# One weight tensor of 128 long rows in place of eight tensors of contiguous tiles

**Profile.** One profiled execution on the slowest core, in us unless ns is written; L12 is line 12 of the kernel. 1 busy time (PEld: TensorE's weight loads), 2 busy tenths in 40 slices (PEclk: granted clock), 3 DMA queues, 4 the chain that ended last, 5 costly groups with the idle time before them and its releaser, 6 DMA issues.

```text
span 538.6 us, 4186 instructions; the slowest of 8 cores (534.5 to 538.6 us)
## 1 busy us (share of the span) xinstructions
PE 411.7 (76%) x1824; PEld 151.8 (28%) x1824; DVE 35.6 (7%) x115; ACT 32.4 (6%) x81; POOL 25.7 (5%) x47
## 2 busy tenths in 40 slices
PE   5799989976878796777878777656767677577684
PEld 1343435422222351322312222212223122122131
DVE  2001323104000000000000000000000000000003
ACT  0000223200010000000000000000000000000010
POOL 6830000000000000000000000000000000000000
PEclk9999999988887888877787889899888988998799
DMA  8999999999999999999999999999999999999992
GB/s 238 327 335 340 333 347 338 336 341 341 341 331 350 341 341 344 339 349 346 338 343 348 347 343 341 347 344 342 339 349 329 348 341 344 327 352 339 346 327 76
DMA packets 13273, 178.66 MB, mean 332 GB/s; under 512 B 1476, under 2 KB 1732, under 8 KB 2376
## 3 DMA queue, kind: packets, MB, share of 16 engines
q1 hardware_dynamic: 13104, 178.32, 97.1%
q10 hardware_dynamic: 152, 0.08, 0.1%
HBM read 177.87 MB, written 0.52 MB: 331 GB/s over the span
## 4 chain that ended last, share of the span: by engine, by line
DMA 98%; PE 1%; DVE 1%; issue 0%; SPq 0%; DVEq 0%
DMA raw<-in_w_gu 50%; DMA raw<-in_w_dn 23%; DMA raw<-in_w_out 9%; DMA raw<-in_w_q 9%; DMA raw<-in_w_kv 4%; DMA raw<-in_w_end 2%; PE ps L622 1%; DVE y_row L556 0%; DVE y_row L545 0%; DVEq L134 0%; SPq L285 0%; SPq L273 0%; PE ps L687 0%; SPq L272 0%; SPq L283 0%
## 5 line engine op out<-in xcount | busy, mean ns | idle before, releaser
L600 PE MATMUL ps<-raw,x1t 128*64 128x512 f32 x704 | 195.6, 707 | 71.8 <-DMA raw<-in_w_gu 71.0
L600 PEld LDWEIGHTS ps<-raw,x1t 128*64 128x64 f32 x704 | 56.6, 157 | 201.9 <-issue 115.1
L610 PE MATMUL ps<-raw,hm 128*64 128x384 f32 (+2 forms) x480 | 85.7, 506 | 28.3 <-DMA raw<-in_w_dn 28.3
L610 PEld LDWEIGHTS ps<-raw,hm 128*64 128x64 f32 x480 | 35.6, 149 | 84.8 <-issue 69.1
L610 PE MATMUL ps<-raw,o_cols 128*64 128x512 f32 x128 | 31.9, 629 | 4.6 <-DMA raw<-in_w_out 4.6
L531 DVE TENSOR_TENSOR hm<-sg,ps 128x256 f32<-128x256 f32 x11 | 4.6, 421 | 377.7 <-ACT sg L395 377.7
L600 PE MATMUL ps<-raw,head 128*64 128x512 f32 x128 | 29.4, 599 | 0.0
L388 ACT ACTIVATE gu_rows<-ps 128x512 f32<-128x512 f32 x11 | 6.6, 597 | 332.7 <-PE ps L600 332.7
L328 POOL TENSOR_TENSOR y_row<-y_row,ln 128x384 f32<-128x384 f32 x1 | 1.0, 992 | 502.2 <-ACT y_row L420 502.2
L323 POOL TENSOR_SCALAR bias<-head 64x192 f32<-64x192 f32 x32 | 21.9, 684 | 5.7 <-DMA head<-in_head 3.2
L585 PE MATMUL ps<-raw 128*128 128x512 f32 x32 | 17.1, 684 | 5.5 <-DMA raw<-in_w_kv 5.5
(11 more groups left out here) (76 smaller groups left out, 112.0 us busy)
## 6 DMA issues: line engine op xcount, KB each, us to landing
raw<-in_w_gu SPq DMA_DIRECT2D x44, 2048.0 KB, 24.6
raw<-in_w_dn SPq DMA_DIRECT2D x20, 2048.0 KB, 24.6
raw<-in_w_q SPq DMA_DIRECT2D x8, 2048.0 KB, 25.1
raw<-in_w_out SPq DMA_DIRECT2D x8, 2048.0 KB, 24.7
raw<-in_w_kv SPq DMA_DIRECT2D x2, 2048.0 KB, 18.1
raw<-in_w_end SPq DMA_DIRECT2D x2, 1024.0 KB, 11.4
raw<-in_w_end SPq DMA_DIRECT2D x2, 768.0 KB, 18.3
raw<-in_x_halo SPq DMA_DIRECT2D x1, 1024.0 KB, 9.0
```

Source lines behind the costliest of these rows:

```text
L600: step = nc.tensor.matmul(ps[half(h), bank, :], lhs(piece.part, b), slot[:, columns(2 * b + h)], start=first, stop=last)
L610: step = nc.tensor.matmul(ps[half(h), bank, 0:width], lhs, slot[:, cols], start=first, stop=last)
```

**Old kernel.**

| what | value |
|---|---|
| median of 2 runs | 540.13 us (539.73 to 540.53) |
| profiled execution | 540.73 us |
| its span on the slowest core, 7 | 538.6 us |
| spans of the eight cores | 534.5 to 538.6 us |
| TensorE busy | 411.7 us (76%) |
| the DMA queue of the loads, share of 16 engines | 97.1% |

**Reference program.**

```python
y = swa_sink_attention(x, a_w_in, a_sinks, a_w_out)
x = layer_norm(ALPHA * x + y, ln_g[0], ln_b[0])
x = layer_norm(ALPHA * x + swiglu_ffn(x, ffn_w_gate_up, ffn_w_down), ln_g[1], ln_b[1])
```

**Modification.** All weights go into one tensor, `w_rows`, of 128 rows. Row p holds, load after load in the order of the stream, all that partition p gets. `AT` is the running sum of the loads' columns, and load n is the slice of columns `AT[n]` to `AT[n + 1]` of all 128 rows. There are 344,064 columns of weights, and 1,024 columns of zeros (`ROW_GAP`) at the end of each row that nothing reads, so that a row is 345,088 columns or 1,380,352 bytes long, which is 337 times 4,096. The loads, their sizes, slots, waits and destinations, and all work of the compute engines, stay as they are. The inputs become four where they were eleven.

```diff
--- before.py
+++ after.py
@@ -21,6 +21,8 @@
 HALO = WINDOW
 MASKED = 1.0e30
 BANK = 512
+
+ROW_GAP = 1024
 PIECE_COLS = 4 * BANK
 
 
@@ -70,12 +72,12 @@
     return loads
 
 
-def trunk_rows(nc, head_rows, x_halo, ln2_in, w_kv, w_q, w_out, w_gu, w_dn, w_end0, w_end1, w_end2, out):
+def trunk_rows(nc, head_rows, x_halo, ln2_in, w_rows, ff_chunks, out):
     T = out.shape[0] // 2
     D = 2 * out.shape[1]
     KD = D // P
     KEYS = HALO + T
-    FF_CHUNKS = w_dn.shape[0] // 2 + 1
+    FF_CHUNKS = ff_chunks
     PAIRS = GQA // 2
     SCALE = HEAD_DIM ** -0.5
     SLOPE = [2.0 ** (-8.0 * (h + 1) / N_HEADS) for h in range(N_HEADS)]
@@ -112,24 +114,16 @@
     ATT_BANKS = ((0, 1), (2, 3), (4, 6), (5, 7))
     SPREADS = 4
 
-    def source(load):
-        piece = STREAM[load.first]
-        if piece.kind == "kv":
-            both = w_kv[piece.part // 2]
-        elif piece.kind == "q":
-            both = w_q[(8 * piece.chunk + piece.part) // 2]
-        elif piece.kind == "o":
-            both = w_out[(4 * piece.chunk + piece.part) // 2]
-        elif piece.kind == "gu":
-            both = w_gu[(8 * piece.chunk + piece.part) // 2]
-        elif piece.kind == "d":
-            both = w_dn[(4 * piece.chunk + piece.part) // 2]
-        else:
-            both = (w_end0, w_end1, w_end2)[piece.chunk][piece.part]
-        return both[:, :]
-
     def cols_of(load):
         return sum(STREAM[load.first + b].cols for b in range(load.count))
+
+    AT = [0]
+    for load in LOADS:
+        AT.append(AT[-1] + cols_of(load))
+
+    def source(n):
+
+        return w_rows[:, AT[n]:AT[n + 1]]
 
     with ExitStack() as ctx:
         def sb(name, shape, dt=F32, scope=ctx):
@@ -282,7 +276,7 @@
                     ahead = n - IN_FLIGHT
                     sp.wait_ge(raw_in[ahead % SLOTS], 16 * (ahead // SLOTS + 1))
                 at, cols = load.slot * PIECE_COLS, cols_of(load)
-                sp.dma_start(ring[:, at:at + cols], source(load)).then_inc(raw_in[n % SLOTS], 16)
+                sp.dma_start(ring[:, at:at + cols], source(n)).then_inc(raw_in[n % SLOTS], 16)
 
             for made, n in enumerate((1, 0)):
                 sp.wait_ge(out_made, made + 1)
@@ -792,10 +786,6 @@
     KD = D // P
     Q_DIM = N_HEADS * HEAD_DIM
 
-    def two_a_row(pieces):
-        return np.ascontiguousarray(pieces.reshape(-1, 2, P, PIECE_COLS).transpose(0, 2, 1, 3))\
-            .reshape(-1, P, 2 * PIECE_COLS)
-
     def columns_of(rows):
         return np.ascontiguousarray(rows.T.reshape(KD, P, rows.shape[0]).transpose(1, 0, 2))
 
@@ -819,13 +809,22 @@
         "w_dn": w_dn[:last].reshape(-1, P, PIECE_COLS),
         "ln2": np.concatenate([np.asarray(inputs[n])[0, 1].reshape(2, D // 2) for n in ("ln_g", "ln_b")]),
     }
-    for name in ("w_kv", "w_q", "w_out", "w_gu", "w_dn"):
-        shared[name] = two_a_row(shared[name])
     for n, (_, at, width) in enumerate(SEGMENTS):
 
         end = np.ascontiguousarray(w_dn[last:].reshape(4 // END_BLOCKS[n], END_BLOCKS[n], P, 2, D // 2)
                                    [..., at:at + width].transpose(0, 2, 1, 3, 4)).reshape(-1, P, 2 * END_BLOCKS[n] * width)
         shared[f"w_end{n}"] = end
+    stream = weight_stream(ff_chunks)
+    of_kind = {"kv": ("w_kv", 4), "q": ("w_q", 8), "o": ("w_out", 4), "gu": ("w_gu", 8), "d": ("w_dn", 4)}
+    rows = []
+    for piece in stream:
+        if piece.kind == "e":
+            rows.append(shared[f"w_end{piece.chunk}"][piece.part])
+        else:
+            name, parts = of_kind[piece.kind]
+            rows.append(shared[name][parts * piece.chunk + piece.part])
+    rows.append(np.zeros((P, ROW_GAP), np.float32))
+    shared = {"ln2": shared["ln2"], "w_rows": np.concatenate(rows, axis=1)}
     sinks = np.repeat(np.asarray(inputs["a_sinks"])[0].reshape(-1, 2).T, T, axis=0)
     ln1 = np.stack([np.asarray(inputs[n])[0, 0].reshape(2, KD // 2, P).transpose(2, 1, 0) for n in ("ln_g", "ln_b")],
                    axis=1).reshape(P, 2 * KD)
@@ -844,10 +843,10 @@
         })
 
     nc = bacc.Bacc("TRN2", target_bir_lowering=False, num_devices=1)
-    order = ["head", "x_halo", "ln2", "w_kv", "w_q", "w_out", "w_gu", "w_dn", "w_end0", "w_end1", "w_end2"]
+    order = ["head", "x_halo", "ln2", "w_rows"]
     args = [nc.dram_tensor(f"in_{n}", maps[0][n].shape, F32, kind="ExternalInput").ap() for n in order]
     result = nc.dram_tensor("out_rows", (2 * T, D // 2), F32, kind="ExternalOutput").ap()
-    trunk_rows(nc, *args, result)
+    trunk_rows(nc, *args, ff_chunks, result)
     run = run_bass_kernel_spmd(nc, [{f"in_{n}": m[n] for n in order} for m in maps], core_ids=list(range(N_CORES)))
 
     rows = [run.results[core]["out_rows"] for core in range(N_CORES)]
```

**Forecast.** A memory-side limit, flat 341 GB/s, bounds the kernel. Start 2.11, first transfer 21.35, 20 links 495.85, end 9.59, tail 9.70 and 2.13 outside the span make 540.7 us; the median is 0.6 lower, so 540.0, range 524 to 563.

**Effect.** Run time went down by 1.0%.

The changed kernel takes 535.91 us, median of 11 runs (534.92 to 537.09), against 541.4 us for the kernel before, median of 10 runs beside them. The ratio is 0.990, 95% interval 0.9886 to 0.9914: 5.5 us or 1.0% less. That is inside the 2% that the prediction counts as no change, but the interval leaves out 1, so the difference is real.

The account below looks back on a forecast made before the run.

Parts of the forecast that it names:

- the forecast of no change: Whole kernel: time stays within 2%, 529 to 551 us, predicted 540.0; chance 0.58 together with (d).
- links: Load stream: one 2 MB load issued when the load four ahead landed, standing for four loads; forecast 24.5 to 25.0 us.
- slices: The profile's 40 time slices with their DMA rates; the forecast expected them to stay at 341 GB/s.
- What bounds the kernel: Load stream: a chain 98% DMA, at a flat 341 GB/s, taken as a limit on the memory side or close to one.
- (d): Load stream: the limit is in the engines or on the SBUF side, so nothing changes; 540 us, 0.58 with the forecast.
- the three slices: 31st, 35th and 13th slices, where cores 6 and 7 dip and rise together, read as a sign of shared memory.
- Bytes and packets stay: Loads' queue: each 16 KB row stays its own packet, so bytes and the 13,104 packets are unchanged; 0 us.
- I take 0: Load addresses: new row distances cost 0 us, since the rate was the same across tensors and 16 KB rows seem long enough.
- Rival (a): Load addresses: odd multiples of 4 KB between rows avoid collisions, every link as the best; 523 to 524 us, chance 0.18.
- Rival (b): Load addresses: scattered rows cost, the worst slice's rate held throughout; 22.6 us more, about 563 us, chance 0.18.
- Rival (c): Load addresses: rows about a megabyte apart put concurrent reads on few memory parts; 110 us more, about 650 us, chance 0.06.
- What would show it: Signs in the profile after: link times, slice rates, packet count, `w_used` waits; forecast wrong if mean link moves over 0.5 us.

Follow-up runs that it names:

- e1: Against the kernel before: all weights in one flat tensor, each load still one contiguous 2 MB block, rows 16 KB apart; 551.52 us, ratio 1.0006.
- e3: The changed kernel without its 1,024 columns of zeros, rows 21 x 64 KB apart; 544.86 us, ratio 0.988 to the kernel before.
- e2: As e1, with 4 KB of zeros behind each row, rows 20 KB apart; 545.52 us, ratio 0.9896 to the kernel before.
- e4: The changed kernel with rows exactly 2 MB (2,097,152 bytes) apart; 1194.02 us, 2.17 times the kernel before.
- e12: The changed kernel with rows 2 MB and 4 KB apart; 578.85 us, ratio 1.0467 to the kernel before.
- e11: As e7 but 32 loads sharing a block, rows 512 KB apart, then 320 KB; 579.22 us, ratio 1.0473 to the kernel before.
- e7: Against the kernel before: one tensor, four loads sharing a block, rows 64 KB apart, no padding; 535.72 us, ratio 0.9893.
- e8: Against the kernel before: one tensor, one load a block, 256 bytes of zeros behind each row; 537.86 us, ratio 0.993.
- e10: Against the kernel before: one tensor, one load a block, each row overlapping the next by 256 bytes, other weights arriving; 549.83 us, ratio 0.995.
- e9: As e1, but each row of a 2 MB load read without its last 16 bytes; 552.54 us, ratio 1.0003 to the kernel before.

**Why the prediction was right or wrong.**

The measured ratio of 0.990 lies within the forecast of no change over 2%, and 535.9 us in the range. The forecast held because the effect is small between these two layouts, not because its reason for 0 was right; that part was luck. By its own signs it missed narrowly: links of 24.42 to 24.46 us instead of 24.5 to 25.0, slices around 345 instead of 341.

*What bounds the kernel*: right as to the place. The same instructions in the same order with other addresses changed the time and the rate, over the whole stream, and the spans of the eight cores went from 534.5 to 538.6 us down to 530.8 to 533.5. That rules out (d), a limit that doesn't depend on where the memory is read, for the last per cent, and for 2.17 times all the more. But 341 GB/s wasn't the limit itself, as 345 were reached. Of the three slices that were to show that cores 6 and 7 share something, two do: in the 31st and the 35th they have 327 to 329 and the other six 338 to 346. The 13th doesn't: there all eight cores are high, 343 to 352.

*Bytes and packets stay*: right, 13,104 packets and 178.32 MB in both pages.

*"I take 0"*: wrong, the term was -5.5 us. The step that failed is the argument for it: "the rate is the same whether the loads come from one tensor or alternate between two", and "a row of 16 KB ... seems long enough for the memory not to mind where the next begins". e1 confirms the first half, and it says nothing about the second. Every load of 2 MB in the earlier trace rows had rows exactly 16 KB apart, so the rows that I compared didn't vary the one thing which the change varies. The memory does mind: 16 KB between starts costs 1% against 20, 48 or 64 KB.

*Rival (a), the new distances help*: right in kind, wrong in size and in its explanation. It was priced at 16 to 17 us, and 5.5 came, a third. The links went from 24.79 to 24.42 us on core 7, and not to 23.97. "Every link as the best one" was too much: all slices rose by some 3 GB/s, and the spread between good and weak ones is nearly as wide as before. And it doesn't take odd multiples of 4 KB, as 64 KB and 21 x 64 KB do the same.

*Rival (b), scattered rows cost*: fell. Reads of 16 KB that stand alone 1.38 MB apart (the change, e3) are as fast as rows 20 KB apart in one block (e2).

*Rival (c), rows may collide*: it exists, but not at this row length. I priced it at 650 us with a megabyte or so between rows; at 1.38 MB nothing of it is seen, with the padding (337 x 4 KB) or without (e3); at 512 KB the kernel takes 4.7% longer than before, at 2 MB 2.17 times as long, far more than I had allowed. The Trainium skill, "DMA: Bandwidth & Descriptors", latency and other measured facts, has copies between HBM tensors slow down at row pitches that are large powers of two, 207 GB/s at 512 KiB and 164 at 2 MiB, and 4 KiB of padding on a pitch of 4 MiB bring the full rate back. The direction agrees with e4 and e12. But in these loads on 8 cores the rate at 2 MB is 157 GB/s where the layout of before gives 336 (e1), 512 KB is already slow (312 GB/s in e11), and 4 KB on top of 2 MB restore most and not all. The same section of the Trainium skill also advises to lay tiles out contiguously. That is the layout of before, which here is 1% from the best. Where the Trainium skill and these runs differ, the runs decide for such loads.

*What would show it*: I wrote that a wait on `w_used` in the chain would mean that I had misread the change. The chain of core 6 has such a wait in it, and so has that of core 4 before the change, so the sign was badly chosen: it tells nothing of the change. The other sign, links that move by more than 0.5 us, did not come; they moved by 0.25 to 0.37.

What is open: why starts at these spacings cost time. That they share a part of the memory is a guess; no run looked inside. Open too is what the 345 GB/s are that the changed kernel reaches (e2 and e3, on another chip, have 339 to 341). The Trainium skill, "HBM Reference", specifications, puts a core's share at about 358 GB/s with both cores of a pair streaming. 345 is 96% of that. No run here had one core of a pair idle, so it was not shown that this is the shared memory's ceiling.

**What to carry to other kernels.**

When a stream of loads from memory is the limit, the spacing of the rows within one load is a term of its own: try two or three spacings of the same bytes before anything is tuned around the rate, and keep away from 512 KB and 2 MB between rows. One tensor with a row for each partition is as good as blocks of four loads or 4 KB of padding; what makes it safe is its row length, which grows with the model, so that a length near 2 MB would need another layout, not only 4 KB of padding. And before a term is set to zero because rows of the trace agree, ask whether those rows vary what the change varies.

**What the runs showed of the hardware that was not expected.**

- Contiguous blocks of 2 MB aren't the fastest source. With starts exactly 16 KB apart they are read 1% slower than with 20 KB (e2) or 64 KB (e7), and 256 bytes more (e8) or less (e10) bring back about two thirds and one half of that.
- Rows 2 MB apart are read at 157 GB/s on core 4 (e4), where contiguous blocks give 336 on the same core of the same chip (e1), and the DMA engines show as busy as before.
- Rows 512 KB apart give 312 GB/s, rows 320 KB apart 338, in the same execution (e11).
- 4 KB on top of 2 MB leave 4.7%, with a rate that depends on the place in the row: 346 GB/s in the best slice, 257 in the worst of those between the first and the last (e12).
- The same kernel before took 541 to 542 us in two of the four sessions and 551 to 553 in the other two. From 100 to 500 us the contiguous layout ran at 342 GB/s on core 4 in a session of the first kind (before) and at 336 on core 4 in those of the second (e1, e9). The ratios of the layouts with the whole gain agree across three sessions (0.988 to 0.9904). So times are only to be compared within one session. Whether the chip or the session makes the difference was not tried.
